# Five weight loads of a decoder layer's last product, each issued as two transfers: 120 rows and 8 rows

### Which function is being tuned?

```python
def hybrid_layer(x, w_in, ..., w_ff1, w_ff2, ln2_g, ln2_b):
    proj = x @ w_in
    ...
    h = layer_norm(ALPHA * x + mixed, ln1_g, ln1_b)
    f = jnp.square(jax.nn.relu(h @ w_ff1)) @ w_ff2
    return layer_norm(ALPHA * h + f, ln2_g, ln2_b)
```

### Which lines change?

Units 4, 9, 14, 19 and 24 of `w_ff2` are loaded with two transfers each, one of the first 120 rows (480 KB) and one of the last 8 rows (32 KB), issued one after the other into the same slot on the same semaphore. The count that TensorE waits for in these slots grows by 16. All else is as before.

```diff
 NRAW, NLATE = 20, 24
+
+TWO_PARTS = [("ff2", 4 + 5 * i) for i in range(5)]
...
         for n, u in enumerate(LOADS):
-            _count[SLOT[n]] += 16 * len(load(u))
+            _count[SLOT[n]] += 16 * len(load(u)) * (2 if u in TWO_PARTS else 1)
             RAW_COUNT[u] = _count[SLOT[n]]
...
                 for first, src in load(u):
+                    if u in TWO_PARTS:
+                        for part in (slice(0, 120), slice(120, P)):
+                            sp.dma_start(raw_place(u)[part, first:first + src.shape[1]], src[part, :]).then_inc(raw_in[SLOT[n]], 16)
+                        continue
                     sp.dma_start(raw_place(u)[:, first:first + src.shape[1]], src).then_inc(raw_in[SLOT[n]], 16)
```

### What does the profiler show before the change?

One profiled execution on the slowest core, in us unless ns is written; L12 is line 12 of the kernel. 1 busy time (PEld: TensorE's weight loads), 2 busy tenths in 40 slices (PEclk: granted clock), 3 DMA queues, 4 the chain that ended last, 5 costly groups with the idle time before them and its releaser, 6 DMA issues.

```text
span 217.8 us, 2863 instructions; the slowest of 8 cores (216.2 to 217.8 us)
## 1 busy us (share of the span) xinstructions
PE 195.6 (90%) x1053; PEld 112.1 (51%) x1053; DVE 73.7 (34%) x160; ACT 71.2 (33%) x142; POOL 52.5 (24%) x61
## 2 busy tenths in 40 slices
PE   3499989999999998999999889479999999999760
PEld 0499878899997667434344354233333343332120
DVE  0788583976469124226323130320000020000013
ACT  4457459566371238332242850020212111000000
POOL 1588685495469342100000000000000000000000
PEclk9999999999999999999999999959999999999995
DMA  7899999999999999999999999999999999999401
GB/s 156 232 306 304 312 290 341 312 329 319 299 326 314 314 349 333 318 341 273 305 346 308 324 306 330 308 319 337 332 340 330 341 339 317 316 348 311 166 11 50
DMA packets 20216, 64.53 MB, mean 296 GB/s; under 512 B 2405, under 2 KB 2791, under 8 KB 20202
## 3 DMA queue, kind: packets, MB, share of 16 engines
q1 hardware_dynamic: 19896, 64.20, 91.9%
q10 hardware_dynamic: 306, 0.15, 0.2%
HBM read 64.08 MB, written 0.26 MB: 295 GB/s over the span
## 4 chain that ended last, share of the span: by engine, by line
PE 69%; DMA 14%; SPq 6%; ACT 4%; DVE 3%; issue 2%; DVEq 0%; ACTq 0%
PE bank L927 33%; PE bank L883 19%; DMA late_raw_loads_of_values<-in_w_ff 8%; DMA raw_loads<-in_w_in 5%; SPq L399 5%; PE bank L1062 3%; PE bank L878 3%; PE bank L1072 2%; PE bank L1086 1%; PE bank L1128 1%; PE bank L1155 1%; DVE bn_statistics L801 1%; ACT kv_then_probabilities L559 1%; PE bank L1056 1%; ACT L559 1%
## 5 line engine op out<-in xcount | busy, mean ns | idle before, releaser
L423 POOL TENSOR_TENSOR weight_parts<-raw_loads,weight_parts 128x389 fp32r<-128x389 f32 (+2 forms) x25 | 33.2, 1329 | 20.5 <-DVE weight_parts L679 11.4
L883 PE MATMUL bank<-weight_parts,x_t 128*128 128x288 f32 (+1 forms) x168 | 32.7, 353 | 1.3 <-DVE weight_parts L669 1.3
L883 PEld LDWEIGHTS bank<-weight_parts,x_t 128*128 128x128 f32 x168 | 29.2, 205 | 4.3 <-DVE weight_parts L669 1.6
L475 ACT ACTIVATE weight_parts<-raw_loads 128x928 fp32r<-128x928 f32 (+2 forms) x25 | 21.2, 861 | 14.9 <-DMA raw_loads<-in_w_in 11.0
L669 DVE TENSOR_TENSOR weight_parts<-raw_loads,weight_parts 128x635 fp32r<-128x635 f32 (+2 forms) x25 | 18.4, 735 | 8.1 <-ACT weight_parts L475 8.1
L883 PE MATMUL bank<-x_t,weight_parts 128*128 128x384 f32 x96 | 18.1, 336 | 0.0
L883 PEld LDWEIGHTS bank<-x_t,weight_parts 128*128 128x128 f32 x96 | 17.0, 188 | 0.7
L927 PE MATMUL bank<-raw_loads,hidden_t 128*64 128x512 f32 x60 | 14.6, 604 | 1.8 <-DMA raw_loads<-in_w_ff 1.8
L927 PE MATMUL bank<-raw_loads,x_own 128*64 128x512 f32 x64 | 16.1, 608 | 0.0
L927 PE MATMUL bank<-raw_loads,h_t 128*64 128x512 f32 x68 | 15.2, 594 | 0.0
L679 DVE CAST weight_parts<-raw_loads 128x96 fp32r<-128x96 f32 x25 | 13.5, 539 | 3.8 <-DMA raw_loads<-in_w_in 2.3
(11 more groups left out here) (177 smaller groups left out, 255.5 us busy)
## 6 DMA issues: line engine op xcount, KB each, us to landing
raw_loads<-in_w_ff SPq DMA_DIRECT2D x32, 512.0 KB, 19.8
raw_loads<-in_w_in SPq DMA_DIRECT2D x24, 512.0 KB, 18.0
late_raw_loads_of_ring<-in_w_ff SPq DMA_DIRECT2D x19, 512.0 KB, 18.6
raw_loads<-in_w_in SPq DMA_DIRECT2D x8, 336.0 KB, 9.8
late_raw_loads_of_ring<-in_w_out SPq DMA_DIRECT2D x5, 512.0 KB, 11.6
late_raw_loads_of_values<-in_w_ff SPq DMA_DIRECT2D x5, 512.0 KB, 20.0
raw_loads<-in_x_t SPq DMA_DIRECT2D x8, 256.0 KB, 9.3
raw_loads<-in_w_in SPq DMA_DIRECT2D x8, 256.0 KB, 11.0
```

Of the source, the lines that this page charges most:

```text
L423: nc.gpsimd.tensor_tensor(lo[:, 0:c], src[:, 0:c], high[:, 0:c].bitcast(F32), ALU.subtract).then_inc(w_low_pool, 1)
L475: ins = nc.scalar.activation(high[:, c:], src[:, c:], copy)
L883: ins = nc.tensor.matmul(out_, stationary(s), moving(m), start=first and n == 0, stop=last and n == 2)
```

### How fast was the old version?

| | before |
|---|---|
| time, median of 3 runs | 220.71 us (219.04 to 237.92) |
| the profiled execution's own time | 219.62 us |
| its span on the slowest core (core 1) | 217.8 us (216.2 to 217.8 over the cores) |
| TensorE busy | 195.6 us, 90% of the span |
| read from HBM by that core | 64.08 MB, 295 GB/s over the span |

### What happened to the run time?

New time over old: 1.0511, so slower.

The changed kernel takes 231.11 us against 219.88 us (medians of four runs each; the 220.71 us ahead are the median of the first three): ratio 1.0511, 95% interval 1.0471 to 1.0550. The ratio goes by the fast runs alone; one run of each kernel (237.92 and 238.84 us) was slow. The changed kernel is 5.1% slower; the profiled execution took 230.66 us, with a span of 228.9 us on core 1.

What follows compares the result with a forecast made beforehand. The prediction took the last weights' arrival as the bound. With 6.3 us spared, 0.8 us added and the second slowest engine setting the end, the landing comes 0.5 to 1.5 us earlier: from 219.6 to 218.8 us, range 217.0 to 220.8.

Steps and rivals of the forecast that it cites:

- what bounds the kernel: At the kernel's end: the last weights' arrival, not TensorE; one 18.41 us transfer, 1.10 us of products, an unchanged tail.
- fifteen engines: In the five cut loads: 120 rows go out as eight each over fifteen engines, passing over one of 16.
- the step from rows to time: In the last landing: 6.3 us spared on one engine, 0.8 us added by small parts; net 0.5 to 1.5 us earlier.
- the engine passed over: The DMA engine without rows in the 120-row transfers; if it is the laggard, it is spared 5 x 1.26 = 6.3 us.
- the small parts: The five 8-row transfers: five 4 KB rows to an engine, 0.8 us, perhaps to just the engine passed over.
- the second slowest engine: In the tail: it then sets the end, finishing about 0.5 to 2.5 us before the last, so the gain is not 6.3 us.
- the strongest way to a slower kernel: In the tail: the laggard is not passed over but takes the small rows; end 0.8 us later, near 220.8 us.
- the laggard: In core 1's tail: the one DMA engine of 16 still working until 209 us, a load every 1.26 us; which engine, unknown.

### Why was the prediction wrong?

**The main cause.** The transfers of 120 rows slow the stream of weights down. With the five loads cut into 120 and 8 rows, the 16 DMA engines of core 1 stay busy (share 1.03 to 1.05) but move 236 to 251 GB/s from 160 to 210 us, against 313 to 344 GB/s from 160 to 200 us with whole loads. At the 332 GB/s that whole loads average there, 40 us bring 13.3 MB; at the 242 GB/s that cut ones average, the same bytes take 55 us, an estimated loss of 15 us. Of these 15 us the last landing shows 11.2 us (209.64 to 220.81 us on core 1), and the time 11.2 us as well (219.88 to 231.11); the rest is given back in the last 10 us, which run at 373 to 406 GB/s at first. With the last products halved (256 of 512 columns each), so that the arrival of weights ends the kernel, the 120-row transfers alone, without the 8-row ones, cost 10.7 us (216.42 to 227.07 us).

**Right: what bounds the kernel.** It said that the arrival of the last weights sets the end on the profiled chip, and that the tail behind them would not change. From the last landing to the end it is 8.1 us (8.2 before).

**Right, as far as it goes: fifteen engines.** It took 120 rows for eight rows on each of fifteen engines. The profile counts 35 more packets under 512 B after the change (2,440 instead of 2,405), seven for each pair of transfers; with the 120 rows alone it counts 2,400, one fewer for each of the five loads. With one small completion packet for each engine that takes part, as the Trainium skill tells it (page "DMA: Bandwidth & Descriptors", section "Why a DMA increments its semaphore by 16 and not by 1"), that is 15 + 8 in place of 16, and the trace agrees.

**Wrong: the step from rows to time.** The prediction gave the engine passed over 6.3 us less work and the small parts 0.8 us more, both at the 25 to 29 GB/s of a single engine in the tail. From these, and because the second slowest engine would then set the end, it expected the last landing 0.5 to 1.5 us earlier; it came 11.2 us later. It assumed without saying so that the fifteen engines would take their eight rows, and all engines the loads around them, at the rate that they have in transfers of 128 rows. They do not: the rate fell from 332 to 242 GB/s, and 15 us of stream time over five loads is 3.0 us each, about twice the 1.6 us that a whole 512 KB load takes at 332 GB/s. The uncut loads slowed too: four of five loads in the stretch are whole, yet only 4% of the 4 KB packets took 170 ns or less, against 82% before (core 1, 160 to 190 us; median 273 against 159 ns). For the same reason the strongest way to a slower kernel, in which the slow engine takes the small rows as well at a cost of 0.8 us, missed the price by more than ten times. (Its end was put near 220.8 us; 219.6 + 0.8 is 220.4.)

**Why the rows are slow.** With 64 rows, their place decides it. Loading only rows 0 to 63 of the five units gave 273 to 317 GB/s over the cores, only rows 32 to 95 gave 334 to 338, with equal bytes and equal counts of everything. The Trainium skill's page "SBUF — State Buffer" (section "Door 1: The DMA port swizzle") has rows 32 apart within a half of 64 share one of 16 ports, so that rows 0 to 63 reach 8 ports and rows 32 to 95 all 16; the runs agree. That the place of the rows costs the loss with 64 rows is thus shown; that shared ports are the reason rests on the page's map. That the 120 rows lose by the same collision is argued from it and not shown: by that map, if each of the fifteen engines takes eight consecutive rows, engines four apart within a half of 64 write the same ports, but no row of a trace names an engine or a port. A second share, from the fifteen-engine split itself, was not separated. Why nearly all packets slow down, and not only those of the cut loads and of engines that meet them, is open.

**Not the other suspects.** Two transfers of 128 rows by 512 columns in place of one kept 326 to 333 GB/s (329 to 337 with one), so neither a second issue nor the shared semaphore is the cause. The 8-row transfers are not either: with both parts the cost was 10.7 us as well (216.42 to 227.14 us, products halved).

**Open: the laggard.** A load every 1.25 us ends the changed kernel as it ended the one before (1.26 us between the last loads; the prediction gave this pace to all seven that TensorE waits for, but the first two gaps are 1.66 and 1.40 us). It is the pace of one engine: eight packets of 159 ns take 1.27 us. Whether the engine passed over was the laggard of before cannot be read from the trace, and with the stream slowed by 15 us it no longer mattered.

### What carries over to other kernels?

A load cut by rows is not the same work in two pieces: which rows a transfer takes can slow the whole queue, here from 332 to 242 GB/s for five loads cut at row 120. A load cut by columns over all 128 rows kept the rate (326 to 333 GB/s); whether any cut mends an uneven finish of the engines, no run here shows. Look at GB/s beside the DMA share: a share at 1.0 with falling GB/s says that the same bytes occupy the engines for longer. And where one engine's spared time is counted as gain, check first that the others keep their rate.

### What did the runs show of the hardware that was not expected?

- The granted clock differed between comparisons of the same kernel. In the first comparison the kernel before took 219.88 us with a clock of 1.00 (2.4 GHz) in its last product. In two later ones it took 229.91 and 229.54 us; the traces beside the first of these show 0.81 from about 155 us on (on nearly all cores), between the two levels of 1.2 and 2.4 GHz, with TensorE busy throughout, and a product of 512 columns takes 699 to 701 ns in place of 592 to 604. Whether the chip made the difference is not shown. In that comparison 1.31 MB fewer loads did not shorten the kernel.
- The busy share hardly tells a slow stream from a fast one. On core 1 the stretches of 10 us from 160 us show 1.03 to 1.05 at 236 to 251 GB/s with the loads cut at row 120, and 0.99 to 1.01 at 313 to 344 with whole ones; core 0 after the change shows 1.00 at 268 from 200 to 210 us.
- On core 1 after the change TensorE's clock fell to 0.50 (1.2 GHz) from 196 to 206 us, after two gaps of 1.26 and 1.21 us between loads, and a unit's four products took 1.97 us in place of 1.08. Core 0 kept a clock of 1.00 there, although it was busy for only 6.21 us of 190 to 200 and 5.54 us of 200 to 210.
